# Attention with a predicated copy in place of mask matmuls, together with a new statistics block, broadcast, input order and ranks

## The diff under test

The scale moves into Q, and K is padded with zeros for each of the two key/value heads in place of Q, so one matmul gives the scores of two heads. In these, a predicated copy on VectorE writes this block's valid scores over the invalid ones of the block before; column 128 then takes the sink, and maximum, exponential and sum run over 129 columns in place of 256 and a sink apart. The 128 merged probabilities are transposed, split by two 0/1 products (VectorE for this block, GpSimd for the one before), and multiplied with V in steps of two. The sum of squares becomes one block of 32 matmuls; the root is split into three bf16 parts on three rows, which one bf16 matmul a column group adds up and spreads. x is loaded first, weights from the third on wait for it, and the order's tie-break goes by the kind of an operation (FFN or not). The diff, cut:

```diff
--- before.py
+++ after.py
@@ constants @@
-RS_C = 0.703952253
+RS_C = 0.5 * 0.703952253
 NCORES = 8
 NS = 2
...
 QUANT = 16
-CLS = False
+RANK_PE = (0, 1)
+RANK_EV = (1, 0)
 SILU = "tanh"
 HW = True
...
+ROOT = "newton"
+SPLIT = True
 STORE_LAG = 4
+FIRST_W = 2
 
 NF, NM, BIN, CW, CB, BA, BI, LAM, BO, BQ, BK, AO, NPV = 0, 64, 96, 112, 144, 152, 160, 168, 176, 184, 192, 200, 208
@@ schedule: the key of an operation @@
+                    key = (round(st * QUANT), RANK_PE[o.kind] if e == "pe" else RANK_EV[o.kind], -pr)
                     if best is None or key < best[0]:
@@ build_program: constants on the chip @@
+        E.put("dve", lambda e: e.memset(LE[:, :], 1.0), [], ["LE"])
+        E.put("pool", lambda e: e.affine_select(out=LE[:, :], in_=LE[:, :], pattern=[[-1, 128]],
+                                                compare_op=ALU.is_ge, fill=0.0, base=0, channel_multiplier=1),
+              ["LE"], ["LE"])
...
+            E.put("dve", lambda e: e.memset(KEEP[:, 0:1], -1), [], ["KEEP"])
+            E.put("dve", lambda e: e.memset(KEEP[:, 1:2], -256), [], ["KEEP"])
+            for j, (hi, lo) in ((0, (-65536, 0)), (1, (-256, -65536))):
+                for c, v in ((0, hi), (1, lo)):
+                    E.put("dve", lambda e, c=c, v=v: e.memset(ROWI[:, 0:1], v), [], [("BIG", 0, 1)])
+                    E.put("dve", lambda e, j=j, c=c: e.copy_predicated(
+                        KEEP[:, c:c + 1], ROWS[:, j:j + 1].bitcast(I32), ROWI[:, 0:1]),
+                        ["ROWS", ("BIG", 0, 1)], ["KEEP"])
@@ rstd @@
-            for q in range(4):
-                def fn(e, q=q):
-                    ins = None
-                    for kc in (2 * q, 2 * q + 1):
-                        for g in range(4):
-                            ins = nc.tensor.matmul(PS[b1][32 * g:32 * g + 32, 0:128], lhsT=ONES[:, 0:32],
-                                                   rhs=src[:, kc, g * 128:(g + 1) * 128], start=(kc == 0),
-                                                   stop=(kc == 7), tile_position=(0, 32 * g))
-                    return ins
-                rec.add("pe", fn, [(name, s, 2 * q), (name, s, 2 * q + 1), "ONES"], [("PS", b1)], occ=0.12,
-                        lat=0.12 + MM_TAIL)
+
+            def fn(e):
+                ins = None
+                for kc in range(NCH):
+                    for g in range(4):
+                        ins = nc.tensor.matmul(PS[b1][32 * g:32 * g + 32, 0:128], lhsT=ONES[:, 0:32],
+                                               rhs=src[:, kc, g * 128:(g + 1) * 128], start=(kc == 0), stop=(kc == 7),
+                                               tile_position=(0, 32 * g))
+                return ins
+            rec.add("pe", fn, rows(name, s) + ["ONES"], [("PS", b1)], occ=0.65, lat=0.65 + MM_TAIL)
...
+                Yi, Zi, Vi = Y.bitcast(I32), Z.bitcast(I32), V.bitcast(I32)
+                dve(lambda e: e.tensor_scalar(out=Zi, in0=Yi, scalar1=KEEP[:, 0:1], scalar2=None,
+                                              op0=ALU.bitwise_and), [rY], [rZ], 0.24)
+                dve(lambda e: e.tensor_scalar(out=Vi, in0=Yi, scalar1=KEEP[:, 1:2], scalar2=None,
+                                              op0=ALU.bitwise_and), [rY], [rV], 0.24)
+                YB = Y.bitcast(BF16)[:, 0:128]
+                dve(lambda e: e.tensor_tensor(out=YB, in0=Z, in1=V, op=ALU.subtract), [rZ, rV], [rY], sm)
...
-                    ins = nc.tensor.matmul(PS[b2][:, g * 128:(g + 1) * 128], lhsT=SEL[:, g:g + 1].broadcast_to([128, 128]), rhs=Y, start=True,
-                                           stop=True)
+                    ins = nc.tensor.matmul(PS[b2][:, g * 128:(g + 1) * 128],
+                                           lhsT=SEL[:, g:g + 1].broadcast_to([128, 128]),
+                                           rhs=(YB if SPLIT else Y), start=True, stop=True)
@@ ffn: kind of an operation (also 1 for the down projection, 0 elsewhere) @@
                 early_io(s, final)
+            rec.kind = 1
             for j in range(NFF):
                 if early and j == 12:
+                    rec.kind = 0
                     early_stats(s)
+                    rec.kind = 1
@@ attn: buffers, K, V, Q @@
-            QZ = BIGb[:, 0:8192].rearrange("p (c h t) -> p c h t", c=8, h=2)
-            KT = BIGb[:, 8192:8192 + 128 + T]
...
+            Q = BIGb[:, 0:4096].rearrange("p (c t) -> p c t", c=8)
+            KZ = BIGb[:, 4096:4096 + 2 * (128 + T)].rearrange("p (h t) -> p h t", h=2)
+            V = BIGb[:, 5632:5632 + (NB_ + 1) * 128].rearrange("p (b m) -> p b m", b=NB_ + 1)
...
-            dve(lambda e: e.memset(QZ[64:128, :, 0, :], 0.0), [], rQZ, 3.47)
-            dve(lambda e: e.memset(QZ[0:64, :, 1, :], 0.0), [], rQZ, 3.47)
-            dve(lambda e: e.memset(VP[:, 1:NB_ + 1, 0, 64:128], 0.0), [], rVP, 0.27)
...
+            dve(lambda e: e.memset(KZ[64:128, 0, :], 0.0), [], rKZ, 0.6)
+            dve(lambda e: e.memset(KZ[0:64, 1, :], 0.0), [], rKZ, 0.6)
...
-            act(KT[:, 128:128 + T], PS[b], AF.Identity, [("PS", b)], rKT, ptr=1, bias=PV[:, BK:BK + 1], scale=1.0)
+            act(KZ[0:64, 0, 128:128 + T], PS[b][0:64, :], AF.Identity, [("PS", b)], rKZ, ptr=1, bias=PV[0:64, BK:BK + 1],
+                scale=1.0)
+            act(KZ[64:128, 1, 128:128 + T], PS[b][64:128, :], AF.Identity, [("PS", b)], rKZ, ptr=1,
+                bias=PV[64:128, BK:BK + 1], scale=1.0)
...
+                out=V[:, 1:NB_ + 1, :], in0=PS[b].rearrange("p (b m) -> p b m", b=NB_),
+                in1=BC[:, 0:128].unsqueeze(1).broadcast_to([128, NB_, 128]), op=ALU.add), [("PS", b)], rV, 0.686)
...
-                    act(QZ[0:64, c, 0, :], PS[b][0:64, :], AF.Identity, [("PS", b)], rQ[c], ptr=1,
-                        bias=PV[0:64, BQ + c:BQ + c + 1], scale=1.0)
-                    act(QZ[64:128, c, 1, :], PS[b][64:128, :], AF.Identity, [("PS", b)], rQ[c], ptr=1,
-                        bias=PV[64:128, BQ + c:BQ + c + 1], scale=1.0)
+                    act(Q[:, c, :], PS[b], AF.Identity, [("PS", b)], rQ[c], ptr=1, bias=CL[:, 48 + c:49 + c],
+                        scale=SCALE)
@@ attn: phaseA @@
+                kk = i % NEE
...
-                    for hf in range(2):
-                        mm(PSALL[:, (b + hp) * 512 + hf * 256:(b + hp) * 512 + (hf + 1) * 256],
-                           [(QZ[:, c, hf, n * 128:(n + 1) * 128], KT[:, n * 128:n * 128 + 256], 256),
-                            (IDENT[:, :], mk[:, :], 256)],
-                           rQ[c] + rKT + ["IDENT"], [("PS", b + hp)])
...
-                    dve(lambda e, bank=bank, mxc=mxc: e.tensor_reduce(
-                        out=ST[s][:, kk, mxc:mxc + 1], in_=PS[bank], axis=AX.X, op=ALU.max),
-                        [("PS", bank)], [("ST", s, kk, 0, hp)], 0.685)
...
+                    b = nb(s)
+                    S4 = PS[b].rearrange("p (h w j) -> p h w j", h=2, w=2)
+                    S2 = PS[b].rearrange("p (h r) -> p h r", h=2)
+                    mm(PS[b], [(Q[:, c, n * 128:(n + 1) * 128], KZ[:, :, n * 128:n * 128 + 256], 512)], rQ[c] + rKZ,
+                       [("PS", b)])
+                    if k == 0 and n == 0:
+                        dve(lambda e, S4=S4: e.memset(S4[:, :, 0, :], -30000.0), [], [("PS", b)], 0.42)
+                    dve(lambda e, S4=S4: e.copy_predicated(
+                        S4[:, :, 0, :], LE[:, :].bitcast(I32).unsqueeze(1).broadcast_to([128, 2, 128]), S4[:, :, 1, :]),
+                        [("PS", b)], [("PS", b)], 0.45)
+                    dve(lambda e, S4=S4, c=c: e.tensor_copy(out=S4[:, :, 1, 0], in_=BC[:, 128 + 2 * c:130 + 2 * c]),
+                        [("PS", b)], [("PS", b)], 0.15)
+                    dve(lambda e, S2=S2, hp=hp: e.tensor_reduce(
+                        out=ST[s][:, kk, hp:hp + 1], in_=S2[:, :, 0:129], axis=AX.XY, op=ALU.max, negate=True),
+                        [("PS", b)], [("ST", s, kk, 0, hp)], 0.42)
                     for hf in range(2):
                         hh = 2 * hp + hf
-                        rec.add("act", lambda e, bank=bank, hf=hf, hh=hh, ngc=ngc: e.activation(
-                            out=EEs[kk][:, hh, :], in_=PSALL[:, bank * 512 + hf * 256:bank * 512 + (hf + 1) * 256],
-                            func=AF.Exp, bias=ST[s][:, kk, ngc:ngc + 1], scale=SCALE,
+                        rec.add("act", lambda e, S2=S2, hf=hf, hh=hh, hp=hp: e.activation(
+                            out=EEs[kk][:, hh, 0:129], in_=S2[:, hf, 0:129],
+                            func=AF.Exp, bias=ST[s][:, kk, hp:hp + 1], scale=1.0,
...
-                    rec.add("act", lambda e, hp=hp, ngc=ngc: e.activation(
-                        out=ST[s][:, kk, 6 + 2 * hp:8 + 2 * hp],
-                        in_=BC[:, 128 + 4 * g + 2 * hp:128 + 4 * g + 2 * hp + 2],
-                        func=AF.Exp, bias=ST[s][:, kk, ngc:ngc + 1], scale=1.0),
@@ attn: phaseB @@
```

(129 more changed lines are left out.)

124 lines of the change are left out of this document (58 added, 66 removed).

## The computation

```python
for layer in range(2):
    h = h + 0.5 * rms_norm(swiglu(rms_norm(h, g), wg, wu, wd), g2)      # 1024 -> 2816 -> 1024
    m = rglru_mixer(rms_norm(h, g3)) if layer == 0 else swa_sink_attention(rms_norm(h, g3))
    h = h + rms_norm(m, g4)
    h = h + 0.5 * rms_norm(swiglu(rms_norm(h, g5), wg2, wu2, wd2), g6)
# swa_sink_attention: 16 query heads of 64, 2 key/value heads, blocks of 128 queries against
# 256 keys (the block before and this one); query i may see key j where 0 <= i + 128 - j < 128
scores = jnp.where(valid, q @ k.T * 0.125, -1e30)
probs = softmax(concat([scores, sink], -1))[..., :-1]      # one learned sink per head
out = (probs @ v) @ w_o + b_o
```

## Baseline

| | |
|---|---|
| median of 3 runs | 5283.59 us (5279.61 to 5420.65) |
| profiled execution | 5289.41 us, span of its slowest core 5288.1 us |
| TensorE busy | 4880.1 us (92%) |
| VectorE busy | 2575.0 us (49%) |
| ScalarE busy | 2116.6 us (40%) |
| GpSimd busy | 212.5 us (4%) |
| mean granted TensorE clock of that core | 0.970 |
| chain that ended last | TensorE 81%, VectorE 7%, DMA 5%, issue 5%, ScalarE 1% |

### Its profile

One profiled execution on the slowest core, in us unless ns is written; L12 is line 12 of the kernel. 1 busy time (PEld: TensorE's weight loads), 2 busy tenths in 40 slices (PEclk: granted clock), 3 DMA queues, 4 the chain that ended last, 5 costly groups with the idle time before them and its releaser, 6 DMA issues.

```text
span 5288.1 us, 85181 instructions; the slowest of 8 cores (5253.8 to 5288.1 us)
## 1 busy us (share of the span) xinstructions
PE 4880.1 (92%) x26944; PEld 2300.7 (44%) x26944; DVE 2575.0 (49%) x5287; ACT 2116.6 (40%) x4207; POOL 212.5 (4%) x361
## 2 busy tenths in 40 slices
PE   5798799999999989899999989999999998989978
PEld 2343344545444434454544434454544443445443
DVE  2353443655356363656445455355545535355542
ACT  1251522625344261444526244263534426244351
POOL 1000000011000000000000000000000000000000
PEclk9999899999999999999999999999999999999989
DMA  8868786389445433343545443425443534433334
GB/s 188 192 172 202 168 200 170 117 213 216 156 147 155 139 127 136 108 147 132 165 149 161 139 135 118 142 100 171 131 160 135 168 128 136 138 116 125 132 107 116
DMA packets 250584, 787.45 MB, mean 149 GB/s; under 512 B 28592, under 2 KB 28848, under 8 KB 250160
## 3 DMA queue, kind: packets, MB, share of 16 engines
q1 hardware_dynamic: 206496, 654.58, 37.0%
q0 software_dynamic: 43664, 127.42, 13.5%
HBM read 748.34 MB, written 114.82 MB: 163 GB/s over the span
## 4 chain that ended last, share of the span: by engine, by line
PE 81%; DVE 7%; DMA 5%; issue 5%; ACT 1%; SPq 0%; DVEq 0%; POOL 0%; ACTq 0%; POOLq 0%
PE psall L431 77%; DVE X L529 2%; PE psall L493 2%; DMA W<-wdn 2%; DMA W<-wgu 1%; PE psall L466 1%; DVE FB L527 1%; PE psall L861 1%; DMA W<-bdn 1%; ACT FB L439 1%; DVE BIG L761 1%; DMA W<-wmix 1%; DVE BIG L614 0%; DVE SG L611 0%; DMA X<-xT 0%
## 5 line engine op out<-in xcount | busy, mean ns | idle before, releaser
L431 PE MATMUL psall<-XN,W 128*128 128x512 bf16 x12864 | 3019.1, 383 | 151.3 <-DVE HST L732 31.2
L431 PEld LDWEIGHTS psall<-XN,W 128*128 128x128 bf16 x12864 | 1230.9, 99 | 1613.1 <-issue 275.9
L431 PE MATMUL psall<-BIG,W 128*128 128x512 bf16 x5632 | 1309.3, 382 | 54.0 <-DMA W<-wdn 39.1
L439 ACT ACTIVATE SG<-psall 128x512 f32<-128x512 f32 x704 | 419.3, 598 | 1561.7 <-PE psall L431 1312.5
L614 DVE TENSOR_TENSOR BIG<-SG,psall 128x512 bf16<-128x512 f32 x704 | 477.1, 683 | 827.6 <-PE psall L431 823.6
L431 PEld LDWEIGHTS psall<-BIG,W 128*128 128x128 bf16 x5632 | 546.8, 98 | 715.5 <-issue 96.4
L611 DVE SCALAR_TENSOR_TENSOR SG<-SG,psall 128x512 f32<-128x512 f32 x704 | 478.4, 684 | 667.8 <-ACT SG L439 352.0
L439 ACT ACTIVATE FB<-psall 128x512 f32<-128x512 f32 (+1 forms) x384 | 282.9, 742 | 497.9 <-PE psall L431 487.4
L439 ACT ACTIVATE SQ<-X 128x512 bf16<-128x512 f32 x336 | 207.9, 630 | 213.1 <-DVE X L529 162.4
L512 DVE SCALAR_TENSOR_TENSOR XN<-X,PV,psall 128x512 bf16<-128x512 f32 x336 | 228.7, 741 | 125.2 <-PE psall L493 124.9
L814 DVE TENSOR_REDUCE ST<-psall 128x1 f32<-128x512 f32 x256 | 169.4, 686 | 242.9 <-PE psall L431 241.8
(11 more groups left out here) (96 smaller groups left out, 3025.2 us busy)
## 6 DMA issues: line engine op xcount, KB each, us to landing
W<-bgu SPq DMA_DIRECT2D x616, 512.0 KB, 4.6
W<-bdn SPq DMA_DIRECT2D x448, 352.0 KB, 4.2
W<-bmix SPq DMA_DIRECT2D x147, 512.0 KB, 4.9
W<-wgu POOLq DMA_DIRECT2D x88, 512.0 KB, 11.6
bgu<-W SPq DMA_DIRECT2D x88, 512.0 KB, 11.0
W<-wdn POOLq DMA_DIRECT2D x64, 352.0 KB, 10.9
bdn<-W SPq DMA_DIRECT2D x64, 352.0 KB, 8.1
outT<-X POOLq DMA_DIRECT2D x64, 256.0 KB, 5.3
```

Source lines behind the costliest of these rows:

```text
L431: ins = nc.tensor.matmul(out_ap, lhsT=la, rhs=ra, start=(start and i == 0), stop=(stop and i == n - 1))
L439: rec.add("act", lambda e: e.activation(out=out, in_=in_, func=func, **kw), reads, writes, occ=t - 0.095, lat=t, tab=tab)
```

## Timing with the edit

The kernel now needs 7.6% less time.

| | before | after |
|---|---|---|
| undisturbed runs | 5280 to 5284 us | 4877 to 4881 us |
| ratio, 95% interval | | 0.9238 (0.9198 to 0.9278) |
| profiled core 5: span | 5288.1 us | 4878.1 us |
| granted TensorE clock, core 5 | 0.970 | 0.981 |

Times and ratios here leave out executions in which one die ran at a lower clock; where a profiled execution had such a die, its rows are of core 0, on the other one.

What follows compares the result with a forecast made beforehand. TensorE, busy for 92% of the span, was taken as the bound. 245 us of its work and 25 us at the start go, 45 us return as waits: 5284 - 270 + 45, about 5060 us, 8 times in 10 between 4970 and 5165.

Steps and rivals of the forecast that it cites:

- Masks: Attention's mask matmuls on TensorE: their removal takes off 70 us, between 137.9 us busy and 60 us by columns.
- Spread in bf16: The norms' float32 broadcast of the root, 116.5 us on TensorE, becomes 384 bf16 matmuls of 32 us: 85 us go.
- Transposes: Attention's transposes of the probabilities on TensorE: half of them go, 40 us.
- Scores and value products: Attention's matmuls on TensorE become 512 of 512 columns at 0.235 us: 30 us taken off.
- Statistics: The norms' sums of squares on TensorE, 110.3 us, run in one block instead of four: 20 us off.
- Earlier input: Kernel start: TensorE waits 47.7 us for the first squares; loading the input first takes 25 us off.
- about 45 to come back as waits: TensorE waits in the longer chain from score to value product and the weights' first pass return 45 of 270 us.
- What counts is TensorE time removed: Whole kernel: TensorE, busy 92% of the span with streams interleaved, is the bound; VectorE at 49% has room.
- The other side: Attention's chain limits each of 128 steps; 2 us more each is 256 us, staying near 5290 us; within 2% had 0.08.
- called about even: VectorE's work: zeroing of Q and half of each score reduction go; predicated copies, sink copies and mask products come.

## Review

### Why the prediction was right in sign and too small

**The main cause of the measured outcome is the new order of the two streams, and the forecast had no term for it.** The change breaks ties in the order by kind: TensorE takes norms and mixers first and fills in with the other stream's FFN, VectorE and ScalarE take the FFN's work first; the streams' offset goes from 100 to 60. Put alone on the kernel before, this took 3.5% off (5104 to 5113 us, ratio 0.965), 185 us of the 5290 that the kernel before took beside it. Taken out of the changed kernel, it put that from 4879 to about 5363 us (1.0132 of before): with the old order all the rest of the change together made the kernel slower, though TensorE's own work was 157 us less. The changed kernel stands at 5215 us (0.9857) with the new offset and no ranks, at 5000 (0.945) with the rank on TensorE added, and at 4879 (0.9238) with both: by the ratios, and added in this order, about 145 us for the offset, 215 for TensorE's rank and 110 for the other engines'. I read the new key in the diff as a tie-break and left it out of the sum; but starts are rounded before they are compared, and what the ranks do with the ties is worth the 325 us of the last two.

**The sum, term by term.** Masks: 70 us forecast, 73 measured. Spread in bf16: 85 forecast, 76. Transposes: 40 and 33. Scores and value products: 30 and 38, but the 30 had no working (by the 0.235 us of a 512-column matmul both kernels need 120 us for them), and what it was right about is that the 64-wide value products run in pairs side by side, 36 us where that price gives 60. Statistics: 20 forecast, 43 measured (35 by the kernel with the four blocks put back: 90.7 against 56.0 us, and 24 more in the matmuls just ahead of a block); this is the one of the five that was mis-sized. Together 245 and 263. Earlier input: 25 and 31. That the sum comes so close is luck in part: with the new order alone these five rows fell from 472 to 425 us with the same matmuls (the masks from 73 to 57, near the 60 that the count of columns gave), and it is from there that the rest of the change takes them to 208, 216 us less.

**The step that failed: "about 45 to come back as waits", and the order put at nothing.** The sum let TensorE's idle time grow by 45 us, in the longer attention chain and the weights' first pass. It fell by 80 us, from 344.5 to 264.7, and the order did that: alone on the kernel before it took 85 us of idle time, 42 ahead of attention's matmuls and 43 elsewhere, and 91 us of own time (each matmul counted from its start to the next one's) with the same matmuls. With the order in place, the rest of the change moved the idle time by 5 us only. The waits that the forecast named did come, 48 us ahead of attention's matmuls where the order alone had left none; but 43 us went elsewhere, above all in waits for squares (93 to 45 us), and the forecast had nothing for that either. Idle time in this kernel is what is left when neither stream has a matmul ready, above all when both are in their norms at once: with the old order in the changed kernel it was 607 us; with the offset alone put right 563, of which 168 ahead of the sums of squares and 137 ahead of the spread of the root; with the rank on TensorE alone 341, of which 97 behind gate products; with both 265.

**"What counts is TensorE time removed" was half right.** All of the change but the order is worth some 220 us in the new order (0.965 to 0.9238) and costs some 70 in the old one (1.0132). The clearest case: in the new order the new attention against the old is worth 250 us, of which 112 are own time and 136 idle time, because a shorter attention leaves the other stream's down projection to cover the norm that follows; with the old attention both streams were in norms at once behind the first attention of each of the four pairs of tiles, and TensorE was busy for 14 of 50 us there. This hangs on the lengths of the stages in this schedule, and a count of matmuls could not have shown it.

**The other side** (the longer chain becomes what each step waits for) did not come about. Of the 48 us of idle time ahead of attention's matmuls, 0.4 us for each of 128 steps where I had asked what 2 us would do, 25 are waits for the scaled probabilities ahead of the transposes and 1.8 for GpSimd's product, though that takes 1.2 us a step; the attention of a tile takes 52 to 61 us from its first to its last score matmul where the kernel before took 105 to 116. VectorE, called about even, has 100 us more work (2575 to 2676), and TensorE never waits longer than 4.4 us for it.

**The clock.** The unchanged 512-column matmuls cost 36 us less, and the mean granted clock rose from 0.970 to 0.981. By the records, 23 of the 36 us are in matmuls at the lower clock (320 of them before, 205 after), and 16 have another reason: the matmul ahead of a block of sums of squares takes 309 ns to the next start in place of 216, and there are 245 of these before and 74 after (3 us go the other way elsewhere). With the old order in the changed kernel the mean clock was 0.939, and 0.69 in a 60 us stretch with 37 us of TensorE work, against 1.00 in one with 55. So idle time is paid twice: in itself, and in slower matmuls around it. The Trainium skill ("TensorE: Matmul & The Clock Gate", Part 1) says that the clock is halved when the engine goes idle and restored by activity. These rows agree: the clock records of the cores read here hold two levels alone, 2.4 GHz and the half of it, 1.2 GHz, and a mean of 0.69 is a mixture of the two.

What stays open: why, with the old order, the changed kernel idles so much more than the kernel before (607 against 345 us) was seen in where the stages fall, not isolated; and the input order and the bf16 spread were not run by themselves, so that their shares are the trace's. The ranks were not run with the old offset either, so that the shares of offset and ranks hold for the order in which they were added.

### What to carry to other kernels

In a kernel that interleaves two independent streams, look first at what each stream does while the other is in its norms or its mixer, and price the order as a term of its own: here it was worth nearly as much by itself as all the rest, and without it the rest made the kernel slower by 1.3%. A rank that lets the narrow, latency-bound stages go first on the bottleneck engine, and the wide stage's consumers go first on the others, is a cheap thing to try. When stages get shorter, tune the offset between the streams again.

### What the runs showed of the hardware

**Narrow matmuls in different column groups run side by side.** The value products are now 256 matmuls of 512 columns on 64 columns of the array, in pairs for the two halves: 36.0 us of own time, 141 ns each, where a full-width score matmul of 512 columns takes 228. The 32-wide ones on squares take 18 ns in a block of 32, and 30 in blocks of 8, where a 128-column matmul at full width takes 56. The Trainium skill ("TensorEngine Tiling (Array Packing)", Theoretical Speedup) gives up to 2 times for 64 columns and 4 times for 32; the traces show 1.6 and 3.1. The Trainium skill ("TensorEngine Tiling (Array Packing)", Key Properties) says that a change of the tiling mode drains the engine. The traces agree: at the full clock a 512-column matmul takes 216 ns to the next start ahead of another full-width one, of 512 or of 128 columns, and 309 ns ahead of a 32-wide or a 64-wide one. With the 24 us of these, the 288 more blocks of the kernel with four a norm cost 59 us, or 0.2 us each.

**GpSimd held up VectorE's small bf16 operations.** The scale of the probabilities works on half of what it did, 128 columns of bf16 in place of 256, and yet takes 349 ns on average where it took 281. The 369 of 512 that meet no product of GpSimd take 244 ns, the 143 that do 622 on average and up to 1881. VectorE's and GpSimd's timelines of the changed kernel (start, us, instruction) show one:

```profile
2298.85 1.49 DVE L882 TENSOR_SCALAR BIG<-BIG,ST 128x128 bf16<-128x128 bf16 x4
```

```profile
2298.66 1.14 POOL L910 TENSOR_TENSOR FB<-FB,MP 128x512 bf16<-128x512 bf16 x1 [68.14 <-DVE psall L859]
```

Operations that read PSUM are not held up: the predicated copy takes 419 ns with or without, the maximum 416. That is some 54 us of VectorE's time (143 times 378 ns); how much of it is in the 25 us that TensorE waits for this operation is open. The Trainium skill ("SBUF — State Buffer", Who interferes with whom) says that VectorE in a two-port mode and GpSimd exclude each other for a whole instruction. This agrees, if the scale runs in such a mode, which no trace here shows.
